# Zero products ahead of the data, a half-sized preceding block, and reciprocal roots on GpSimd in a hybrid attention layer

## The edit

- **Start.** TensorE multiplies zeros (`keep_warm`, 25 matmuls of 512 columns) until the first data are there, and some more between the first real products. The first five weight halves are handed from ScalarE to VectorE to TensorE in pieces of one 128-row block; tile 0 is split in two parts.
- **Halo.** Only the 64 preceding tokens that are used are loaded. High and low part lie side by side as 128 columns of one stationary operand, so a block takes two matmuls, and VectorE adds the two halves of the result.
- **Roots.** GpSimd computes all reciprocal roots (a power of -0.5 and two Newton steps of four operations) and the scaled sines and cosines.
- **Squares.** Earlier tiles 0 to 5 are squared in three jobs of branch B, tiles 6 to 13 in eight of the steps. Their roots come in three groups.
- **Later stages.** The state updates of the two chunks of a tile alternate, VectorE takes the normalised product GO 0 behind the update 3, banks are exchanged, and the last tile of the output is computed in two halves of 256 columns.

```diff
+            def keep_warm(n, width):
+                for _ in range(n):
+                    ins = mm(bank[D0][:, 0:width], junk[:, 0:P], junk[:, 0:width])
+                return ins
             def key_values(job):
-                for t, (b, c0_) in enumerate(((P0, 0), (P0, 2 * P), (P1, 0))):
...
+                pe.wait_ge(warm_ok, 1)
+                keep_warm(NWARM, W)
+                pe.wait_ge(halo_lo_ok, 1)
+                dst = take(job, P0)
+                for kt in range(KT):
+                    if kt:
+                        keep_warm(5 if kt == KH else 1, W // 2)
+                    pe.wait_ge(first_lo_ok, kt + 1)
+                    mm(dst[:, 0:2 * P], halo[:, kt, :], piece(w_hi, 0, kt), kt == 0, False)
+                    mm(dst[:, 0:2 * P], halo[:, kt, :], piece(w_lo, 0, kt), False, kt == KT - 1)
+                keep_warm(3, W // 2).then_inc(warm_read, 1)
+                for t, (b, c0_) in enumerate(((P0, 2 * P), (P1, 0))):
...
# project_chunk
-                    pe.wait_ge(w_lo_ok, n)
+                    if n >= NPIECED:
+                        pe.wait_ge(w_lo_ok, n - NPIECED + 1)
                     for k in range(KH):
+                        if n < NPIECED and t == 0:
+                            pe.wait_ge(first_lo_ok, pieces_before(n) + k + 1)
...
+            def last_tile(job, toks):
+                for c in range(2):
+                    b = BANKS[job][NT - 1 + c]
+                    dst = take(job, b)
+                    cols_ = slice(c * W // 2, (c + 1) * W // 2)
+                    for kt in range(KT):
+                        r = SLOT[chunk_halves(job)[kt // KH]]
+                        ins = three(dst[:, 0:W // 2], [part[:, kt, :] for part in toks],
+                                    (w_hi[r][:, kt % KH, cols_], w_lo[r][:, kt % KH, cols_]), kt == 0, kt == KT - 1)
+                    ins.then_inc(full[b], 1)
# updates
-                for o, b in enumerate(BANKS[job]):
-                    dst = take(job, b)
+                for o in range(2):
+                    both = [(BANKS["UP", 2 * t + c][o], take(("UP", 2 * t + c), BANKS["UP", 2 * t + c][o]))
+                            for c in range(2)]
                     for h in (2 * o, 2 * o + 1):
-                        ins = mm(dst[:, h % 2 * DV:(h % 2 + 1) * DV], kd_own[t][toks, h * DK:(h + 1) * DK],
...
+                        for c, (b, dst) in enumerate(both):
+                            toks = slice(c * CH, (c + 1) * CH)
+                            ins = mm(dst[:, h % 2 * DV:(h % 2 + 1) * DV], kd_own[t][toks, h * DK:(h + 1) * DK],
...
# VectorE, kind == "kv": the roots and the nine products with sin_t and cos_t go, and
+                    dve.wait_ge(trig_ok, 1)
...
# GpSimd
+            def root(total, scale, dst):
+                n = total.shape[-1]
+                mean, t, power = (nw[k][:, 0:n] for k in (0, 1, 3))
+                link(TS(mean, total, scale, EPS, ALU.mult, ALU.add))
+                link(TT(dst, mean, power, ALU.pow))
+                for k in range(2):
+                    link(TT(t, dst, dst, ALU.mult))
+                    link(TT(t, t, mean, ALU.mult))
+                    link(TS(t, t, -0.5, 1.5, ALU.mult, ALU.add))
+                    ins = TT(dst, dst, t, ALU.mult)
+                    if k == 0:
+                        link(ins)
+                return ins
...
+            pool.wait_ge(sq_ok, NT + 1)
+            link(root(ssum[:, 0:NT + 1], 1.0 / D, rs[:, 0:NT + 1]))
+            TS(half_rs[:, 0:NT + 1], rs[:, 0:NT + 1], 0.5, None, ALU.mult).then_inc(rs_ok, 1)
...
+            for first, end in ROOTS:
+                c = slice(NT + 1 + first, NT + 1 + end)
+                pool.wait_ge(sq_ok, NT + 1 + end)
+                root(ssum[:, c], 1.0 / D, rs[:, c]).then_inc(rs_ok, 1)
...
+            for t in range(NT):
+                pool.wait_ge(osq_ok, t + 1)
+                link(root(osum[:, t, :], 1.0 / DV, ors[:, t, :]))
+                TS(orh[:, t, :], ors[:, t, :], half_rs[:, 1 + t:2 + t], None, ALU.mult).then_inc(orh_ok, 1)
```

More of the change, by code:

```diff
@@ L115 @@
 plan("mA", 0, banks=(K0, D0))
-plan("GO", 1, banks=(M0, M1))
+plan("GO", 1, banks=(P0, P1))
 plan("OA", 0, banks=(K0, D0))
 plan("OA", 1, banks=(M2, M3))
-plan("mA", 1, banks=(P0, P1))
-plan("yA", 0, banks=(M0, M1))
+plan("mA", 1, banks=(M0, M1))
+plan("yA", 0, banks=(P0, P1))
 plan("YT", 0, banks=(K0, D0))
-plan("yA", 1, banks=(P0, P1))
+plan("yA", 1, banks=(M0, M1))
 plan("YT", 1, banks=(M2, M3))
-plan("out", 0, banks=(M0, M1))
-plan("out", 1, banks=(P0, P1))
+plan("out", 0, banks=(P0, P1))
+plan("out", 1, banks=(M0, M1, K0))
 INSIDE = {("zB", 0): [("QT", 0), ("QT", 1)], ("zB", 1): [("PT", 0)],
@@ L134 @@
 HELD = [job for jobs in INSIDE.values() for job in jobs]
+VECTOR_ORDER = [job for job in PLAN if job[0] != ("GO", 0)]
+VECTOR_ORDER.insert([job for job, _ in VECTOR_ORDER].index(("UP", 3)) + 1, (("GO", 0), (M0, M1)))
 INSIDE_AFTER = {("yB", 0): 1, ("out", 0): 1, ("zB", 0): NT + 1, ("qA", 0): NT + 1}
@@ L159 @@
 NRING = 4
+NWARM = 25
+NPIECED = 5
 KEPT = HALF_OF["kA"]
@@ L263, in tile, with build @@
                                             offset=self.take(nbytes) if start is None else start)
-def build(nc, xt, xn, w, wd, wlr, pos, cols, rows, mats, out):
+def build(nc, xh, xt, xn, w, wd, wlr, pos, cols, rows, mats, out):
     f32, f32r, i32 = mybir.dt.float32, mybir.dt.float32r, mybir.dt.int32
@@ L292, in build @@
         pre_t = [token_tile(f"pre_t{n}", pre_t_at + 8 * K1 * n, pre_t_at + 8 * K1 * n + 4 * K1) for n in range(2)]
-        halo = token_tile("halo", pre_t_at, pre_t_at + 4 * K1)
+        halo_raw = tile("halo_raw", [P, KT, CH], f32, pre_t_at)
+        halo = tile("halo", [P, KT, P], f32r, pre_t_at + 4 * K1)
         row_at = mem.take(16 * K1)
@@ L297, in build @@
         row_hi = [tile(f"row_hi{n}", [P, W], f32r, row_at + 4 * K1 * n + 2 * K1) for n in range(NROW)]
-        pre_stat = [tile(f"pre_stat{n}", [P, D], f32, pre_t_at + 4 * K1 * n) for n in range(2)]
         kd_at = mem.take(4 * K1 * NPRE)
+        pre_stat = [tile(f"pre_stat{n}", [P, D], f32, at) for n, at in enumerate(
+            (pre_t_at, pre_t_at + 4 * K1, kd_at + 4 * K1 * (NPRE - 2), kd_at + 4 * K1 * (NPRE - 1)))]
         kd_f = [tile(f"kd_f{n}", [P, QK], f32, kd_at + 4 * K1 * n) for n in range(NPRE)]
@@ L392, in build @@
         half_rs = tile("half_rs", [P, NST], f32)
-        nw = [tile(f"nw{n}", [P, NPRE], f32) for n in range(3)]
+        nw = [tile(f"nw{n}", [P, NPRE], f32) for n in range(4)]
         nsink = tile("nsink", [P, HEADS_B], f32)
@@ L400, in build @@
         first_mean, rms, ers = (tile(n, [P, NT], f32) for n in ("first_mean", "rms", "ers"))
+        third_sum = tile("third_sum", [P, 1], f32)
         assert mem.top <= nc.sbuf_base + nc.sbuf_bytes_remaining, mem.top
@@ L421, in build @@
         w_in = [sem(f"w_in{n}") for n in range(NRING)]
-        own_in = [sem(f"own_in{n}") for n in range(NT + 1)]
+        halo_in, own_in = sem("halo_in"), [sem(f"own_in{t}") for t in range(NT)]
         stat_in = [sem(f"stat_in{n}") for n in range(NT + 1)]
@@ L425, in build @@
         row_in = [sem(f"row_in{n}") for n in range(NROW)]
-        pre_stat_in = [sem(f"pre_stat_in{n}") for n in range(2)]
+        pre_stat_in = [sem(f"pre_stat_in{n}") for n in range(4)]
         first_in = [sem(f"first_in{n}") for n in range(2)]
@@ L430, in build @@
         w_hi_ok, w_lo_ok, w_used = sem("w_hi_ok"), sem("w_lo_ok"), sem("w_used")
-        own_hi_ok = sem("own_hi_ok")
-        own_lo_ok = [sem(f"own_lo_ok{t}") for t in range(NT + 1)]
+        halo_hi_ok, halo_lo_ok, own_hi_ok, own_lo_ok = (
+            sem(n) for n in ("halo_hi_ok", "halo_lo_ok", "own_hi_ok", "own_lo_ok"))
+        halo_sum_ok, no_sum_ok = sem("halo_sum_ok"), sem("no_sum_ok")
         pre_hi_ok, pre_lo_ok = sem("pre_hi_ok"), sem("pre_lo_ok")
@@ L461, in half_cols, with pieces_before, stat_slot, stat_loads @@
             return slice(j * W, (j + 1) * W)
+        OWN_PARTS = [(0, slice(0, KH)), (0, slice(KH, KT)), (1, slice(0, KT))]
+        def pieces_before(n):
+            return 0 if n == 0 else KT + (n - 1) * KH
+        def stat_slot(n):
+            return n % 2 if n < NFIRST else 2 + n % 2
+        def stat_loads(n):
+            return (n if n < NFIRST else n - NFIRST) // 2 + 1
+        def rates_before(s):
+            return 1 if s < NT else 2 + sum(1 for first, _ in ROOTS[1:] if s - NT >= first)
         def wait_full(eng, job, b):
@@ L585, in _ @@
             for t in range(NT):
-                go(own[t][0][:, :, :], xt[1 + t], own_in[1 + t])
+                go(own[t][0][:, :, :], xt[1 + t], own_in[t])
             load_half(1)
@@ L589, in _ @@
             load_half(3)
-            for t in range(NT + 1):
+            go(x_stat[0][CH:P, :], xn[0, CH:P, :], stat_in[0])
+            for t in range(1, NT + 1):
                 go(x_stat[t][:, :], xn[t], stat_in[t])
@@ L613, in _ @@
                     go(bias_b[:, :], rows[:, QK + D:QK + 2 * D], bias_b_in)
```

(86 more changed lines are left out.)

166 lines of the change are left out of this document (84 added, 82 removed), and 4 rows, old and new, of tables (LO_BEFORE, START).

## The program it belongs to

```python
h = rmsnorm(x, g_pre)                              # x: 2048 x 1024, float32
q_a, k_a, v_a, lr_a, z_a, q_b, k_b, v_b, z_b, m_a, m_b = split_cols(h @ w_in)
# branch A: gated linear attention, 4 heads, chunks of 64 tokens
log_a = log_sigmoid(lr_a @ w_decay_up + b_decay_up) / 16
for c in chunks:
    b = cumsum(log_a[c]);  k_dec = k[c] * exp(b[-1] - b)
    S = S * exp(b[-1]) + k_dec.T @ v[c];  o[c] = (q[c] * DK**-0.5) @ S
y_a = (rmsnorm(o, g_gla) * silu(z_a)) @ w_branch_gla
# branch B: queries of a chunk see their chunk and the chunk (64 tokens) before it
qb, kb = rope(q_b), rope(k_b)
p = softmax([qb @ kb_band.T * 64**-0.5, sink])[..., :-1]
y_b = ((p @ vb_band) * silu(z_b)) @ w_branch_swa
y = sigmoid(m_a + bm_a) * y_a + sigmoid(m_b + bm_b) * y_b
out = x + rmsnorm(y @ w_out, g_post)
```

## The kernel as it stood

| | |
|---|---|
| median of 3 runs (lowest to highest) | 500.37 us (488.54 to 501.35) |
| profiled execution | 486.42 us |
| span of the slowest core | 484.6 us |
| spans of the cores | 480.3 to 484.6 us |
| TensorE busy | 460.0 us (95%) |
| VectorE busy | 330.0 us (68%) |
| ScalarE busy | 261.9 us (54%) |
| GpSimd busy | 19.7 us (4%) |
| HBM read | 71.60 MB |

### One profiled run, no edit

One profiled execution on the slowest core, in us unless ns is written; L12 is line 12 of the kernel. 1 busy time (PEld: TensorE's weight loads), 2 busy tenths in 40 slices (PEclk: granted clock), 3 DMA queues, 4 the chain that ended last, 5 costly groups with the idle time before them and its releaser, 6 DMA issues. The chain is left out here.

```text
span 484.6 us, 6823 instructions; the slowest of 8 cores (480.3 to 484.6 us)
## 1 busy us (share of the span) xinstructions
PE 460.0 (95%) x2548; PEld 381.9 (79%) x2548; DVE 330.0 (68%) x588; ACT 261.9 (54%) x486; POOL 19.7 (4%) x39
## 2 busy tenths in 40 slices
PE   1799989989999999999999999999999999999995
PEld 1778868878887888888888888888888987788884
DVE  2599768877677777998888863452652458796743
ACT  3684769977555445645655533541654435445451
POOL 5800000000000000000000000000000000000020
PEclk9989999999999999999999999999999999999998
DMA  6976965396911441232112145322154244229502
GB/s 189 330 281 202 336 253 183 80 327 245 326 54 43 137 147 67 72 103 85 67 66 82 50 143 216 134 93 66 41 183 168 88 173 174 87 88 347 212 7 88
DMA packets 17169, 73.10 MB, mean 151 GB/s; under 512 B 2160, under 2 KB 2416, under 8 KB 12016
## 3 DMA queue, kind: packets, MB, share of 16 engines
q1 hardware_dynamic: 17136, 72.66, 43.9%
HBM read 71.60 MB, written 1.05 MB: 150 GB/s over the span
## 5 line engine op out<-in xcount | busy, mean ns | idle before, releaser
L1197 DVE SCALAR_TENSOR_TENSOR w_lo<-w_raw,col_s,w_hi 128x512 fp32r<-128x512 f32 (+1 forms) x128 | 85.6, 733 | 34.2 <-ACT w_hi L955 34.1
L640 PE MATMUL bank<-w_hi,own_hi 128*128 128x512 f32 (+1 forms) x240 | 94.1, 392 | 5.0 <-DVE w_lo L1197 3.1
L640 PE MATMUL bank<-w_lo,own_hi 128*128 128x512 f32 (+1 forms) x240 | 92.3, 385 | 0.0
L955 ACT ACTIVATE w_hi<-w_raw,col_s 128x512 fp32r<-128x512 f32 (+1 forms) x128 | 79.8, 704 | 23.0 <-DMA w_raw<-in_w 22.9
L640 PE MATMUL bank<-w_hi,own_lo 128*128 128x512 f32 (+1 forms) x240 | 90.2, 385 | 0.0
L640 PEld LDWEIGHTS bank<-w_hi,own_hi 128*128 128x128 f32 x240 | 45.5, 190 | 15.0 <-DVE w_lo L1197 5.1
L640 PEld LDWEIGHTS bank<-w_lo,own_hi 128*128 128x128 f32 x240 | 45.4, 189 | 9.0
L640 PEld LDWEIGHTS bank<-w_hi,own_lo 128*128 128x128 f32 x240 | 45.4, 190 | 8.3
L640 PE MATMUL bank<-w_hi,pre_t_hi 128*128 128x512 f32 x112 | 44.6, 398 | 0.0
L640 PE MATMUL bank<-w_lo,pre_t_hi 128*128 128x512 f32 x112 | 43.8, 391 | 0.0
L640 PE MATMUL bank<-kd_hi,row_hi 128*128 128x512 f32 x112 | 43.7, 390 | 0.0
(11 more groups left out here) (208 smaller groups left out, 815.7 us busy)
## 6 DMA issues: line engine op xcount, KB each, us to landing
w_raw<-in_w SPq DMA_DIRECT2D x40, 1024.0 KB, 6.1
pre_stat<-in_xn SPq DMA_DIRECT2D x14, 512.0 KB, 8.2
pre_t_raw<-in_xt SPq DMA_DIRECT2D x14, 512.0 KB, 3.3
row_raw<-in_xn SPq DMA_DIRECT2D x28, 256.0 KB, 2.6
x_stat<-in_xn SPq DMA_DIRECT2D x3, 512.0 KB, 20.7
w_raw<-in_w SPq DMA_DIRECT2D x2, 512.0 KB, 8.2
own_raw<-in_xt SPq DMA_DIRECT2D x2, 512.0 KB, 10.7
x_end<-in_xn SPq DMA_DIRECT2D x2, 512.0 KB, 8.1
```

The source lines that it names most:

```text
L640: return nc.tensor.matmul(dst, weights, moving, start=start, stop=stop)
L955: ins = A(piece(w_hi, n, k), piece(w_raw, n, k), ACT.Copy, scale=g)
L1197: ins = STT(piece(w_lo, n, k), piece(w_raw, n, k), g, as_f32(piece(w_hi, n, k)), ALU.mult, ALU.subtract)
```

## Forecast, written ahead of the run

TensorE, busy for 460.0 of 484.6 us, was taken to bound the kernel. Start 5, attention 2 and state updates 2 sum to 9 us, from 486.4 to 488.5 us down to 478 us, range 471 to 488 us.

## On the chip

New time over old: 0.9939, so faster.

The kernel after takes 485.0 us (median of 14 runs; the kernel before has a median of 500.79 us in as many). Without the executions in which a die shows a lower clock and takes some per cent longer, the ratio is 0.9939, with a 95% interval of 0.9923 to 0.9955: about 3 us, since 485.0 / 0.9939 is 488. The forecast was 9 us, and 478 us for the time.

What follows compares the result with a forecast made beforehand.

Steps and rivals of the forecast that it cites:

- 5 of them at the start: Start: preceding block, zero products and piecewise weights make 7 us; 5 counted, because VectorE's rotations come behind the roots on GpSimd.
- what the prediction had counted as a gain at 24 to 28 us: Start, TensorE's second weight gap and slow clock behind it: weights handed over piece by piece save 4 us of 4.5.
- earlier data: Start: the half-sized preceding block is loaded and split sooner, about 1 us.
- The way to the other side: Query gate: VectorE waits for GpSimd's chain, TensorE loses the start's gain; with squares delaying recurrence steps, 491 us.
- the 9 and 11 products: Start, behind the second gap: only 9 matmuls begin in 4 us, where 11 begin in 2 us afterwards.
- the 1.5 us that it put on the lower clock: Start, behind the second gap: granted clock of 0.62 and 0.53, about 1.5 us lost.
- Moving the squares out: Attention stage: without the squares, perhaps 2 us of TensorE's gaps between 60 and 120 us go.
- the risk: Recurrence steps: squares delay them; named only within the 491 us case.
- State updates: State updates, 2.96 us per tile: interleaved over two halves of the array they may overlap, 2 us over both tiles.
- The split last tile: Last output tile: worth nothing net, as narrower matmuls cost about what the shorter tail returns.

## Afterwards

### Why the prediction was wrong: the start was worth nothing

**The main cause.** The forecast was a gain of 9 us, 5 of them at the start; about 3 us were measured, and the start has no part in them. The change brings TensorE to the query projection 2.2 us earlier (20.8 us instead of 23.0 us, means of 8 cores) and through it without a gap, but the next thing it needs is made by VectorE: rotated keys, then rotated queries. In the kernel after, VectorE takes 18.2 us from the first rotation to the query transposes (rotations, two weight halves to split, all back to back), and in four variants on one chip that distance was 18.2 us each time. With the change the rotations begin at 39.4 us instead of 34.0 us (means of 8 cores), and so the query transposes at 57.6 us instead of 55.2 us. With the zero products taken out, TensorE began the query projection 0.7 us later, and the kernel took 490.59 us against 490.73 us; with the own rows loaded and squared earlier, and nothing else changed, 487.9 us. The first says that this part of TensorE's earlier start is worth nothing, the second that the start of the rotations is what counts.

**Why the rotations came later.** They need the roots of the own tiles. The last square's sum was read 1.3 us later (means of 8 cores); on the slowest core ScalarE had waited 2.45 us for a weight half in front of the squares. The roots began 1.5 us later (31.43 us instead of 29.96 us). GpSimd needed 8.0 us for roots and scaled sines, where VectorE had needed 4.0 us. Against this, VectorE now splits one of its three weight halves of this stage ahead of the rotations, under GpSimd's chain, which takes 2.7 us out of what follows; 2.94 us of standing still remain on the slowest core. And the halved preceding block has a price on VectorE: it copies and adds the two halves of the result, and the stretch from the first rotation to `kw` grew by 1.0 us (34.77 to 37.12 us before, 40.61 to 43.95 us after, on the slowest cores). `kw` before and after:

```profile
37.12 1.54 DVE L1345 TENSOR_TENSOR kw<-kvn,turn 64x128 f32<-64x128 f32 x6
```
```profile
43.95 1.53 DVE L1423 TENSOR_TENSOR kw<-kvn,turn 64x128 f32<-64x128 f32 x6
```

Together, 1.5 + 4.0 - 2.7 + 1.0 is 3.8 us, and VectorE did end the last query rotation 3.8 us later (57.6 us instead of 53.8 us, means of 8 cores). Eight of GpSimd's small operations taken out brought the query transposes 2.0 us forward and the mean span down by 2.1 us; with these roots and sines put back on VectorE the transposes began 1.7 us earlier. The GPSIMD Engine Reference of the Trainium skill, in its section on engine selection, puts two-input element work on GpSimd at about twice VectorE's time. The chain's 8.0 to 4.0 us has that ratio, but it is made up otherwise: operations on 3 elements follow each other every 0.28 us on an undisturbed GpSimd and every 0.20 us on VectorE, the one power takes 0.88 us, and a part of the 8 us is owed to a VectorE at work beside it (last section).

**The new wait on TensorE.** On the slowest core TensorE stood 3.8 us before the key transposes. Afterwards its granted clock was 0.50, the lower level of 1.2 GHz, until 52 us, and it began 9 products between 48 and 52 us where it began 17 in the 4 us behind, at the full clock. That is what the prediction had counted as a gain at 24 to 28 us; the loss had moved, not gone. But it does not set the query transposes: another core of the same execution had no wait for the keys and a granted clock of 1.00 from 44 to 54 us, and its query transposes, too, waited for VectorE and began at 57.6 us:

```profile
57.63 1.97 PE L793 MATMUL bank<-mat_raw,q_rope 128*128 128x128 f32 x16 [0.96 <-DVE q_rope L1436]
```

**The step that failed.** The prediction gave the start 7 us, 1 of them for earlier data, and kept 5, since "VectorE cannot simply start earlier than it did". The earlier data did not come: the first product of data began at 10.6 us instead of 10.1 us. For the rest it took the right limit and gave it too small a price. The trace before already held the number: VectorE ended the last query rotation at 53.8 us, and the query transposes began at 55.2 us (means of 8 cores; 1.0 to 2.2 us on single cores, on the slowest at 54.57 and 56.74 us):

```profile
53.88 0.69 DVE L1358 TENSOR_TENSOR q_rope<-q_rope,turn 128x512 f32<-128x512 f32 x1
56.74 1.91 PE L717 MATMUL bank<-mat_raw,q_rope 128*128 128x128 f32 x16
```

Without an earlier end of VectorE's work, all that the start could bring there was this 1.4 us. The way to the other side that the prediction named, VectorE standing still in front of GpSimd's chain, is what happened, with 2.5 us lost at the query transposes; it was held for the less likely case, and its total of 491 us did not come about because other terms paid. A reading was off as well, without consequence: the 9 and 11 products that it let begin at 24 to 28 and 28 to 30 us are products at work in these stretches, and 8 and 9 began; the 1.5 us that it put on the lower clock stands for this core, but only four of the eight cores showed that clock there. That 485.0 us lies within the stated 471 to 488 us is owed to the width of the range and not to the start.

**Attention: right in kind, too small.** Moving the squares out was put at 2 us. The stretch from the query transposes to the first product of branch B's output became 3.6 us shorter. With the squares back in their old places alone it took 3.5 us longer.

**The steps: a term left out.** Eight squares and two groups of roots now lie in the 16 recurrence steps, and the steps became 1.4 us longer. With the squares back, they were 1.7 us shorter. The prediction had mentioned the risk only in its way to the other side and left it out of the sum.

**State updates: right.** Predicted 2 us, measured 2.0 us from the first to the last update, as the products of a tile went from 2.96 to 2.00 us. No run undid this alone, so it rests on the two traces. The page TensorE: Matmul & The Clock Gate of the Trainium skill, in its part on packing small matmuls, says that matmuls in different row groups of the array run at the same time; the trace agrees in part, with a factor of 1.48 where two full halves would have given 2.

**The split last tile: right.** It was put at nothing net. From the first product of the output to the start of the last one it took 0.4 us longer, and what follows was 0.4 us shorter (means of 8 cores). No run undid this alone.

**The normalised products: a second term left out.** The roots that scale the output of branch A run on GpSimd now as well, and TensorE waits longer for the products made with them (`oa`; 1.6 us on the slowest core, 0.4 us before). From the first operation of the root to the first of these products it is 4.0 us, where VectorE took 2.7 us:

```profile
421.82 0.17 DVE L1230 TENSOR_SCALAR nw<-osum 128x4 f32<-128x4 f32 x1 [2.16 <-ACT junk L1154]
...
424.48 1.66 DVE L1542 SCALAR_TENSOR_TENSOR oa<-bank,orh,sa 128x256 f32<-128x256 f32 x4
```
```profile
418.91 0.19 POOL L1700 TENSOR_SCALAR nw<-osum 128x4 f32<-128x4 f32 x1 [5.37 <-ACT junk L1243]
...
422.90 1.66 DVE L1613 SCALAR_TENSOR_TENSOR oa<-bank,orh,sa 128x256 f32<-128x256 f32 x4 [6.20 <-POOL orh L1731]
```

The first two lines are of the kernel before, the others of the kernel after. The prediction has no term for this, and no run put these roots back.

Summed up: +2.5, -3.6, +1.4 and -2.0 us leave -1.7 us, and the stretch from the last state update to the branch A output gave 0.7 us back; the mean span fell by 0.9 us. The timed ratio says 3 us. The difference between the two is not settled: the profiled execution of the kernel before, 486.42 us, lies below the five lowest of its 14 timed runs (486.81 to 488.74 us), and the cores of the kernel after lie closer together (spans of 480.6 to 483.1 us instead of 480.3 to 484.6 us), which the slowest core's time rewards and the mean does not. The chip of the experiments points the same way: the kernel after was about 2 us faster there (490.73 against 493.02 us), but on the four cores with the higher clock the mean span was 483.4 us against 483.6 us.

### What to carry to other kernels

An engine that is busy 95% of the time can be sped up at the start for nothing if the work that it needs next comes from another engine: before counting a gain, find the next hand-over and read how long before it the other engine is done. Unless that engine ends earlier, this distance (here 1.4 us) is the most that can be won there. Work moved to an idle, slower engine is nearly free when it passes under something, as 11.5 us of GpSimd did here but for 0.20 us, and costs what stands open when an engine with work queued behind stands in front of it (2.94 us here); so move its inputs forward along with it.

### What the runs showed of the hardware

GpSimd's small operations took two to three times as long while VectorE split weights. GpSimd and VectorE in the kernel after (start us, us, operation):

```profile
34.67 0.19 POOL L1706 TENSOR_TENSOR rs<-rs,nw 128x3 f32<-128x3 f32 x1
34.94 0.19 POOL L1703 TENSOR_TENSOR nw<-rs 128x3 f32<-128x3 f32 x1
...
35.82 0.58 POOL L1705 TENSOR_SCALAR nw<-nw 128x3 f32<-128x3 f32 x1
36.48 0.58 POOL L1706 TENSOR_TENSOR rs<-rs,nw 128x3 f32<-128x3 f32 x1
37.15 0.62 POOL L1715 TENSOR_SCALAR half_rs<-rs 128x3 f32<-128x3 f32 x1
37.76 0.36 POOL L1719 TENSOR_SCALAR cos_r<-cos_t,rs 128x32 f32<-128x32 f32 x1
```
```profile
34.93 2.74 DVE L1296 SCALAR_TENSOR_TENSOR w_lo<-w_raw,col_s,w_hi 128x512 fp32r<-128x512 f32 x4 [5.18 <-ACT w_hi L1034]
```

The same operation (`rs` times `nw`) takes 0.19 us ahead of the split and 0.58 us inside it, which ends at 37.67 us. With the own rows squared earlier, the nine products with sine and cosine took 5.4 us, partly beside two splits, instead of 2.8 us. A busy VectorE alone does not do it: later in the kernel after, VectorE's state updates, which read one tile from SBUF and one from PSUM, run from 409.67 to 413.07 us, and GpSimd's operations beside them take 0.20 us:

```profile
409.67 3.40 DVE L1601 SCALAR_TENSOR_TENSOR state<-state,dtot,bank 128x256 f32<-128x256 f32 x8
```
```profile
410.98 0.20 POOL L1703 TENSOR_TENSOR nw<-ors 128x4 f32<-128x4 f32 x1
411.25 0.20 POOL L1704 TENSOR_TENSOR nw<-nw,nw 128x4 f32<-128x4 f32 x1
```

The GPSIMD Engine Reference of the Trainium skill, in its key points, says that GpSimd shares its SBUF interfaces with VectorE and names contention with VectorE's instructions that have two SBUF inputs. The split reads two SBUF tiles, `w_raw` and `w_hi`, the state update one, and the rows agree. No run took the split away to show it alone.

Behind products of zeros the first products of data ran at the pace of the later ones: on the slowest core of the kernel after, the products of the preceding block with `w_lo` (256 columns) took 0.28 us from the first one on, in the kernel before on the same core mostly 0.41 us, and with the zero products taken out, on core 5 of the experiments' chip, 0.41 us or a little more. The granted clock in the profile reads 1.00 over these stretches in all three, so only the durations show it. The kernel's time did not gain by it (490.59 us without the zero products, 490.73 us with them, on one chip).
